# Two small loads on ScalarE's queue, and eight constant products ahead of block 2's column products

## The chip, the cores and the metric

The kernel runs on all 8 cores of one Trainium2 chip. Every core runs the same program on its own inputs, and the cores do not talk to each other. The time is in device microseconds (us) of the slowest core. A core has a matrix engine (PE, with its weight loads PEld), a vector engine (DVE), an activation engine (ACT, also called ScalarE), a slower general engine (POOL) and a queue engine (SP); DMA transfers run on 16 DMA engines that a core has, and an engine that issues one spends some time of its own queue on it. The views of a trace show a granted clock for PE, as a share of its full 2.4 GHz; the other level is 1.2 GHz, 0.50.

## The reference, cut to what matters

One layer of a streaming encoder: RMSNorm, one input projection that feeds an mLSTM memory (4 heads) and a sliding-window attention, an output projection, a squared-ReLU MLP and a gated input embedding.

```python
h = _rmsnorm(x, g_mix)
q_m, k_m, v_m, o_m, i_pre, f_pre, q_a, k_a, v_a = _split_cols(h @ w_in)
h_til, c1, n1, m1 = _mlstm_chunkwise(qm, km, vm, i_pre + b_igate, f_pre + b_fgate, c0, n0, m0, chunk)
h_m = jax.nn.sigmoid(o_m) * _rmsnorm(h_til, g_head...)
o_a = _swa_attention(qb, kb, vb, q_pos, k_pos, attn_sinks)
x = x + jnp.concatenate([h_m, o_a], axis=-1) @ w_out
x = x + jnp.square(jax.nn.relu(_rmsnorm(x, g_mlp) @ w_up)) @ w_down
x = x + jax.nn.sigmoid(_rmsnorm(x, g_ple) @ w_ple_gate) * (p @ w_ple_proj)
```

There are 2048 prompt tokens (256 to a core) and 32 decode tokens, 1024 wide. The memory of a chunk needs that of the chunks before it, so each core also works through the keys and values of seven blocks of 256 earlier tokens.

## The kernel before, in words

Every fp32 product that matters is split: an operand is rounded to a high part by ACT, the rest becomes a low part on DVE, and three products (hi x hi, lo x hi, hi x lo; lines 101 to 103) take the place of one. A plan, a list of steps in one order (`make_plan`), is walked by each engine, which does its own share of every step; semaphores hold the engines together.

The work is cut into sets: the first block of tokens (set 0), the decode tokens (set 1, `SET_DEC`), then block 2, 3 and so on, and the core's own tokens last. For each set PE makes keys and values (`k`, `v`, 24 products each for 128 tokens), the gates, and the "column products" (step `cols`, lines 1104 and 1105): small transposes that turn rows of gate values into columns. They wait for a chain of some 17 short instructions on rows of 4 partitions, on DVE and ACT (step `rows`). Behind them stand the state sums (line 1137), and DVE and ACT take the columns to weigh keys and values (lines 1435, 1455, 859). Only behind that does ACT round the next block's tokens (line 775), and DVE subtract (line 1352).

At the start SP issues all loads in one order: `gains` (16 KB), `x_dec` (the decode tokens, 128 KB in runs of 32 numbers), the first half of the first block (`x_raw_first`), then the weights `kv_raw` in eight pieces of 512 KB with other inputs between. PE first runs 11 constant products (line 1058). Then, for each piece of `kv_raw`, come decode products (line 1065, they take `x_dec` multiplied by `gains`, DVE line 1341) and the products of the first block (step `kv0`). DVE's program has line 1341 ahead of everything else that it does for the first block; the low part of a weight piece (line 1360) also waits for the decode products of that piece, since it overwrites the raw weights.

Of the kernel before, what the change touches and what calls it, by code (L numbers as in the profile page):

```python
# [26 lines left out]
P = 128  # L27
D = 1024
KC = D // P
SEQ, DEC, PAST_LEN = 2048, 32, 1024  # L30
# [47 lines left out]
    gains=[P, 4, KC], g_head=[P, HEADS], gate_bias=[HEADS, 2], sinks=[AH],  # L78
# [30 lines left out]
SET_PRE0, SET_DEC, SET_OWN = 0, 1, SETS - 1  # L109
# [16 lines left out]
def set_of(t):  # L126

    return SET_PRE0 if t < T_DEC else SET_DEC if t == T_DEC else (t + 1) // 2


def x_of_set(s):
    return {SET_PRE0: X_PRE0, SET_DEC: X_SIDE}.get(s, s + 1)
# [12 lines left out]
def first_of_set(t):  # L145
    return t in (0, T_DEC) or t > T_DEC and t % 2 == 1


def last_of_set(t):
    return t in (1, T_DEC) or t > T_DEC and t % 2 == 0  # L150
# [7 lines left out]
def rows_of(t):  # L158
    return DEC if t == T_DEC else P
# [44 lines left out]
Y_POOL = (0, 1)  # L204
Y_ORDER = (2, 0, 4, 6)
KEEP_WARM = 5


def normed(o):
# [87 lines left out]
def steps_of(engine):  # L297

    return [entry[:2] for entry in PLAN if len(entry) == 2 or entry[2] == engine]
# [6 lines left out]
def program(nc, a, o):  # L306
# [6 lines left out]
    def sems(names):  # L313
        return [sem(n) for n in names.split()]
# [4 lines left out]
    k_bank, v_bank, gate_bank, small_bank, work = bank[0], bank[1], bank[4], bank[5], (bank[6], bank[7])  # L319
# [79 lines left out]
    ident, ones = consts[:, 0:P], consts[:, P:2 * P]  # L399
# [6 lines left out]
    x_dec = Place(nc, area.next, SBUF_BYTES)("x_dec", [P, KC, DEC])  # L406
    bc_rows = area("bc_rows", [HEADS, 3, MT])
    gains, g_head, gate_bias = area("gains_sb", [P, 4, KC]), area("g_head_sb", [P, HEADS]), area("gate_bias_sb", [HEADS, 2])
# [31 lines left out]
    const_in, gains_in, late_in, causal_in, x_res_in, p_in, wg_in = sems("const_in gains_in late_in causal_in x_res_in p_in wg_in")  # L440
# [11 lines left out]
    x_dec_in, x_dec_made, dec_read, dec_kept = sems("x_dec_in x_dec_made dec_read dec_kept")  # L452
    kva_ps, kva_sb, qs_ps, qs_sb, kT_ps, kT_sb, o_step = sems("kva_ps kva_sb qs_ps qs_sb kT_ps kT_sb o_step")
    S_ps, soft_v, soft_a, PT_ps, PT_sb, oT_done, oT_hi, oT_lo = sems("scores_ps soft_v soft_a probsT_ps probsT_sb oT_ps oT_hi oT_lo")
# [69 lines left out]
    def cols_of(t):  # L524

        s = set_of(t)
        c = cols_dec if s == SET_DEC else cols[s % 2]
        at = 0 if first_of_set(t) else 12
        return c[:, at:at + 4], c[:, at + 4:at + 5], c[:, at + 8:at + 12], c[:, 24:28]

    def rows_tiles(s):

        return (f_dec[:], i_dec[:], a_dec[:], u_dec[:]) if s == SET_DEC else (f_row[:], i_row[:], a_row[:], u_row[:])
# [7 lines left out]
    def unit(u):  # L541

        j, tile = u % GRP, u // GRP
        if tile < 2:
            return j, slice(tile * P, (tile + 1) * P), P, (P, P), tile
        return j, slice(OWN, MT), DECQ, (WINDOW, DEC), tile
# [50 lines left out]
    def _(sp):  # L597
        def load_x(i, halves=(0, 1)):
            if i == X_SIDE + 1:
                x_done(sp, X_SIDE)  # L600
            elif i == X_SIDE + 2:
                x_done(sp, X_MAIN)
            elif i > X_SIDE:
                x_done(sp, i - 2)
            src = a["x_side"] if i == X_SIDE else a["x_main"] if i in (X_MAIN, X_AGAIN) else a["x_pre"][0 if i == X_PRE0 else i - X_SIDE]
            for half in halves:
                part = slice(half * KC // 2, (half + 1) * KC // 2)
                sp.dma_start(raw_of(i)[:, part, 0:x_width(i)], src[:, part, :]).then_inc(x_loaded(i)[half], 16)
# [11 lines left out]
            sp.dma_start(masks[:], a["masks"][max(s, 1)]).then_inc(mask_in, 16)  # L620


        sp.dma_start(gains[:], a["gains"]).then_inc(gains_in, 16)
        sp.dma_start(x_dec[:], a["x_side"][:, :, 0:DEC]).then_inc(x_dec_in, 16)
        load_x(X_PRE0, (0,))
        load_kv(0)
        load_kv(1)
# [81 lines left out]
    def _(pool):  # L709
        pool.memset(eps[:], EPS).then_inc(eps_made, 1)  # L710
        for step, n in steps_of("pool"):
# [19 lines left out]
            elif step == "qs" and n < 2 or step == "att" and 1 <= n < 2 * GRP - 1:  # L731

                u = n if step == "qs" else n + 1
                j, queries, _, _, _ = unit(u)
                if u == 0:
                    pool.wait_ge(x_sq_made, 2 * X_SIDE + 2)
                if u >= 2:
                    pool.wait_ge(S_ps, u - 1)
                pool.wait_ge(qs_sb, min(u + 1, GRP))
                pool.tensor_copy(q_hi[u % 2][:], qa[:, j, queries]).then_inc(q_split, 1)  # L740
                pool.wait_ge(q_split, 2 * u + 1)
                pool.tensor_tensor(q_lo[u % 2][:], qa[:, j, queries], q_hi[u % 2][:], ALU.subtract).then_inc(q_split, 1)
            elif step == "lo" and n < POOL_SLABS:
                pool.wait_ge(slab_hi_made, n + 1)
                pool.tensor_tensor(slab_lo[n][:], slab_raw[n][:], slab_hi[n][:], ALU.subtract).then_inc(slab_lo_made, 1)
            elif step == "take" and n < O_DOWN:
                i = n - O_UP
                pool.wait_ge(up_relu, i + 1)
                if i >= 2:
                    pool.wait_ge(u_lo_made, i - 1)  # L750
                pool.tensor_tensor(u_full[i % 2][:], t_row[i % 2][:], t_row[i % 2][:], ALU.mult).then_inc(u_full_made, 1)  # L751
            elif step == "y":
                for c in Y_POOL:
                    pool.tensor_scalar(x_now[:, c, :], x_now[:, c, :], gains[:, 3, c:c + 1], None, ALU.mult).then_inc(y_gained, 1)
                pool.wait_ge(norm_rs, 3)
                for k, c in enumerate(Y_POOL):
                    pool.wait_ge(y_gained, k + 1)
                    pool.tensor_tensor(x_now[:, c, :], x_now[:, c, :], rs_now[:], ALU.mult).then_inc(y_pool, 1)

    @block.scalar  # L760
    def _(act):

        act.preload_act_table_set("natural_log_exp_and_others")
        for step, n in steps_of("act"):
            if step in ("x0", "x1"):
                i, slot, w, half = n, slot_of(n), x_width(n), int(step == "x1")
# [35 lines left out]
            elif step == "gates":  # L802

                w = DEC if n == SET_DEC else BLK
                f, i, _, _ = rows_tiles(n)
                if n >= 2:
                    act.wait_ge(cols_done, 1 if n == 2 else n)
# [10 lines left out]
            elif step in ("rows", "rowsA", "rowsB", "rowsC"):  # L818
                s = n
# [4 lines left out]
                f, i, x, _ = rows_tiles(s)  # L824
# [17 lines left out]
            elif step == "vt":  # L842
                t, r = n, rows_of(n)
                _, rs_col, _, _ = cols_of(t)
                if t == T_DEC:
                    act.wait_ge(rs_cols_sb, 2)
# [21 lines left out]
            elif step == "kw_dec" or step == "kw" and n in (T_OWN, T_OWN + 1):  # L868
# [3 lines left out]
                _, rs_col, _, _ = cols_of(t)  # L872
# [33 lines left out]
            elif step == "att":  # L906
                if 2 <= n < UNITS + 2:
                    j, queries, r, _, _ = unit(n - 2)
                    act.wait_ge(oT_done, n - 1)
                    act.activation(mix_hi[1][:, j, queries], oT_ps[:, 0:r], ACT.Copy).then_inc(oT_hi, 1)  # L910
                if n < UNITS:
                    j, _, r, keys, _ = unit(n)
# [79 lines left out]
    def _(pe):  # L992
# [26 lines left out]
        def small_bank_read():  # L1019

            for read, last in in_small_bank.items():
                pe.wait_ge(read, last + 1)

        for step, n in steps_of("pe"):
# [14 lines left out]
            elif step == "gates":  # L1039
                s, i = n, x_of_set(n)  # L1040
# [52 lines left out]
                ins.then_inc(k_ps if step == "k" else v_ps, 1)  # L1093
            elif step == "cols":
                s = n
                pe.wait_ge(row_v, (s + 1) * ROW_V)
                small_bank_read()
                in_small_bank[cols_sb] = s
                for tile in range(1 if s == SET_DEC else 2):
                    at = slice(0, DEC) if s == SET_DEC else slice(tile * P, (tile + 1) * P)  # L1100
                    r = DEC if s == SET_DEC else P
                    f, i, _, _ = rows_tiles(s)
                    for k, row in enumerate((f[:, at], rs_of(s)[0:HEADS, at], i[:, at])):
                        pe.transpose(cols_ps[0:r, 12 * tile + 4 * k:12 * tile + 4 * k + 4], row, ident[0:HEADS, 0:HEADS])  # L1104
# [17 lines left out]
            elif step == "upd":  # L1122
                t, r, s = n, rows_of(n), set_of(n)
# [12 lines left out]
                for h in range(HEADS):  # L1136
                    ins = pe.matmul(acc[:, h, 0:VA], kw[t % 2][0:r, h, :], v_of(t)[0:r, h, :],  # L1137
                                    start=first_of_set(t) and h % 2 == 0, stop=last_of_set(t) and h % 2 == 1)
# [40 lines left out]
            elif step == "att":  # L1179
# [10 lines left out]
                if 2 <= n < UNITS + 2:  # L1190
                    u = n - 2
                    j, _, r, keys, _ = unit(u)
                    values = unit_values(u)
                    pe.wait_ge(PT_sb, u + 1)
                    small_bank_read()
                    in_small_bank[oT_lo] = u
                    for g in range(KVH):
                        for part in (0, 1):
                            ins = pe.matmul(oT_ps[g * HD:(g + 1) * HD, 0:r], values[part](g), probsT[0:keys[part], g, part, 0:r], start=part == 0, stop=part == 1)  # L1199
                    ins.then_inc(oT_done, 1)  # L1200
                if 1 <= n < UNITS + 1:
                    u = n - 1
                    j, _, r, keys, _ = unit(u)
# [112 lines left out]
            elif step == "norm":  # L1316
                if n == 2:

                    for _ in range(KEEP_WARM):
                        pe.matmul(acc_bank[0][:, 0:2 * P], ones, consts[:], start=True, stop=True)  # L1320
# [446 lines left out]
```

## Time and profile before

| | us |
|---|---|
| median of three runs | 598.8 (598.04 to 619.38) |
| the profiled execution | 599.32 |
| span of its slowest core (core 4) | 597.5 |
| spans of its other cores | 591.8 to 595.2 |
| PE busy on core 4 | 580.5 (97%) |
| DVE, ACT, POOL busy | 368.0, 281.0, 109.1 |
| chain that ended last: PE, DVE, DMA | 92%, 4%, 2% |

The profiled execution stands 1.8 us above the span of its slowest core and 0.5 us above the median. Since PE is busy nearly all the time, time is lost in two ways: in the short stretches in which PE has nothing to do, and in the stretches in which its clock is at the lower level. A page of averages shows neither; the waits, the timeline and the windows with the granted clock do.

### The profile page before, as it was taken

What the parts mean: (1) busy time and instruction counts of PE and PEld (TensorE: products, weight loads), DVE (VectorE), ACT (ScalarE), POOL (GpSimd) and SP (SyncE); (2) the same over time, 40 slices, a digit from 0 to 9 for tenths busy, and PEclk for the clock granted to TensorE, in tenths of its full rate; (3) what the DMA queues carried; (4) which work ended last, traced back from release to release, by engine and by line L of the source; (5) the groups of instructions that cost most, each with busy time, mean ns of one, the idle gap of its engine ahead of it and who ended that gap; (6) DMA issues with size and microseconds to landing.
All of it is one profiled execution on the core that took longest, in us unless ns stands there. A gap on an engine that the chain in (4) does not pass through costs nothing.

```text
span 597.5 us, 10170 instructions; the slowest of 8 cores (591.8 to 597.5 us)
## 1 busy us (share of the span) xinstructions
PE 580.5 (97%) x3975; PEld 519.4 (87%) x3975; DVE 368.0 (62%) x728; ACT 281.0 (47%) x539; POOL 109.1 (18%) x115
## 2 busy tenths in 40 slices
PE   6999999999999999999999999999999999999994
PEld 4678987878787878789879899999999999999994
DVE  2567477675777676735353449599788454455464
ACT  3856554243544244312275457465555444343663
POOL 0302031312040203000003325222222000010013
PEclk9899998999999999999999999999999999999998
DMA  7950543020202020202207306365555555555501
GB/s 188 308 168 2 159 120 119 1 72 1 72 2 72 0 72 2 72 1 96 73 1 244 129 19 256 118 231 182 194 183 178 181 182 195 182 178 181 173 1 71
DMA packets 25703, 69.91 MB, mean 117 GB/s; under 512 B 3788, under 2 KB 10612, under 8 KB 24760
## 3 DMA queue, kind: packets, MB, share of 16 engines
q1 hardware_dynamic: 25656, 69.26, 34.6%
q8 instruction: 32, 0.52, 0.4%
q14 instruction: 15, 0.12, 0.1%
HBM read 67.49 MB, written 1.86 MB: 116 GB/s over the span
## 4 chain that ended last, share of the span: by engine, by line
PE 92%; DVE 4%; DMA 2%; ACT 1%; issue 1%; SPq 0%; DVEq 0%; ACTq 0%
PE bank L101 25%; PE bank L103 25%; PE bank L102 25%; PE state_sums L1137 3%; DMA kv_raw<-w_kv 2%; PE bank L1199 1%; PE bank L1052 1%; PE bank L1053 1%; PE bank L1037 1%; PE bank L1210 1%; PE bank L1013 1%; PE bank L1104 1%; PE state_sums L1065 1%; PE bank L1259 1%; DVE group_lo L1360 1%
## 5 line engine op out<-in xcount | busy, mean ns | idle before, releaser
L1601 DVE TENSOR_TENSOR slab_lo<-slab_raw,slab_hi 128x1024 fp32r<-128x1024 f32 x76 | 105.0, 1397 | 16.0 <-ACT slab_hi L953 15.9
L101 PE MATMUL bank<-kv_hi,x_hi 128*128 128x512 f32 x256 | 106.3, 415 | 0.7 <-DVE kv_lo L1360 0.7
L953 ACT ACTIVATE slab_hi<-slab_raw 128x1024 fp32r<-128x1024 f32 x82 | 85.4, 1055 | 43.4 <-DMA slab_raw<-slabs 43.3
L103 PE MATMUL bank<-kv_hi,x_lo 128*128 128x512 f32 x256 | 102.3, 400 | 0.0
L102 PE MATMUL bank<-kv_lo,x_hi 128*128 128x512 f32 x256 | 102.2, 399 | 0.0
L101 PE MATMUL bank<-h_hi,slab_hi 128*128 128x260 f32 x320 | 90.6, 283 | 0.0
L103 PE MATMUL bank<-h_hi,slab_lo 128*128 128x260 f32 x320 | 90.3, 282 | 0.0
L102 PE MATMUL bank<-h_lo,slab_hi 128*128 128x260 f32 x320 | 90.2, 282 | 0.0
L103 PE MATMUL bank<-u_hi,slab_lo 128*128 128x260 f32 x256 | 72.3, 283 | 0.0
L101 PE MATMUL bank<-u_hi,slab_hi 128*128 128x260 f32 x256 | 72.3, 282 | 0.0
L102 PE MATMUL bank<-u_lo,slab_hi 128*128 128x260 f32 x256 | 72.1, 282 | 0.0
L720 POOL TENSOR_TENSOR x_sq<-x_sq 128x512 f32<-128x512 f32 (+1 forms) x28 | 38.7, 1382 | 136.1 <-ACT x_sq L780 112.5
L101 PEld LDWEIGHTS bank<-kv_hi,x_hi 128*128 128x128 f32 x256 | 49.1, 192 | 13.9 <-issue 3.5
L101 PEld LDWEIGHTS bank<-h_hi,slab_hi 128*128 128x128 f32 x320 | 60.1, 188 | 0.1
L103 PEld LDWEIGHTS bank<-h_hi,slab_lo 128*128 128x128 f32 x320 | 60.1, 188 | 0.0
L102 PEld LDWEIGHTS bank<-h_lo,slab_hi 128*128 128x128 f32 x320 | 60.1, 188 | 0.1
L103 PEld LDWEIGHTS bank<-kv_hi,x_lo 128*128 128x128 f32 x256 | 49.0, 191 | 11.8
L102 PEld LDWEIGHTS bank<-kv_lo,x_hi 128*128 128x128 f32 x256 | 49.2, 192 | 10.2
L101 PEld LDWEIGHTS bank<-u_hi,slab_hi 128*128 128x128 f32 x256 | 48.2, 188 | 0.0
L103 PEld LDWEIGHTS bank<-u_hi,slab_lo 128*128 128x128 f32 x256 | 48.1, 188 | 0.0
L102 PEld LDWEIGHTS bank<-u_lo,slab_hi 128*128 128x128 f32 x256 | 48.1, 188 | 0.0
L751 POOL TENSOR_TENSOR u_full<-t_row 128x260 f32<-128x260 f32 x32 | 23.2, 726 | 67.8 <-DVE t_row L1628 67.8
(360 smaller groups left out, 1111.4 us busy)
## 6 DMA issues: line engine op xcount, KB each, us to landing
slab_raw<-slabs SPq DMA_DIRECT2D x82, 512.0 KB, 4.5
group_raw<-w_group SPq DMA_DIRECT2D x6, 1024.0 KB, 8.2
x_raw<-x_pre SPq DMA_DIRECT2D x12, 512.0 KB, 5.2
kv_raw<-w_kv SPq DMA_DIRECT2D x8, 512.0 KB, 11.5
x_raw_main<-x_main SPq DMA_DIRECT2D x2, 520.0 KB, 16.5
x_raw<-x_main SPq DMA_DIRECT2D x2, 520.0 KB, 3.9
x_now<-x_main SPq DMA_DIRECT2D x1, 1040.0 KB, 8.8
y<-x_now SPq DMA_DIRECT2D x4, 260.0 KB, 2.4
```

The costliest lines, as they stand in the source:

```text
L101: pe.matmul(out, w_hi, x_hi, start=first, stop=False)
L102: pe.matmul(out, w_hi, x_lo, start=False, stop=False)
L103: return pe.matmul(out, w_lo, x_hi, start=False, stop=last)
L720: pool.tensor_tensor(at[:, to:to + many, :], at[:, to:to + many, :], at[:, add:add + many, :], ALU.add).then_inc(x_summed, 1)
L751: pool.tensor_tensor(u_full[i % 2][:], t_row[i % 2][:], t_row[i % 2][:], ALU.mult).then_inc(u_full_made, 1)
L953: act.activation(slab_hi[n % RING][:], slab_raw[n % RING][:], ACT.Copy).then_inc(slab_hi_made, 1)
L1013: ins = pe.matmul(out[:], q[d, :], keys_of[d, k], start=n == 0, stop=n == 2)
L1037: ins = pe.matmul(ms_ps[:, 0:w], ones, sq_of(n)[:, c, :], start=c == 0, stop=c == many - 1)
L1052: pe.matmul(gate_bank[:, 0:w], w_gate[:, c, :], x_hi[slot_of(i)][:, c, 0:w], start=c == 0, stop=False)
L1053: ins = pe.matmul(gate_bank[:, 0:w], w_gate[:, c, :], x_lo[slot_of(i)][:, c, 0:w], start=False, stop=c == KC - 1)
L1137: ins = pe.matmul(acc[:, h, 0:VA], kw[t % 2][0:r, h, :], v_of(t)[0:r, h, :], start=first_of_set(t) and h % 2 == 0, stop=last_of_set(t) and ...
L1601: dve.tensor_tensor(slab_lo[n % RING][:], slab_raw[n % RING][:], slab_hi[n % RING][:], ALU.subtract).then_inc(slab_lo_made, 1)
```

## The change

Two DMA issues leave SP's queue and stand now on ACT's, behind its table load. On PE, eight plain products of the identity with itself (128 x 128, into a scratch bank that the next writer starts anew) stand ahead of the column products of set 2, behind those of the decode set.

```diff
+COLS_WARM = 8
...
-        sp.dma_start(gains[:], a["gains"]).then_inc(gains_in, 16)
-        sp.dma_start(x_dec[:], a["x_side"][:, :, 0:DEC]).then_inc(x_dec_in, 16)
         load_x(X_PRE0, (0,))
...
         act.preload_act_table_set("natural_log_exp_and_others")
+        act.dma_start(gains[:], a["gains"]).then_inc(gains_in, 16)
+        act.dma_start(x_dec[:], a["x_side"][:, :, 0:DEC]).then_inc(x_dec_in, 16)
...
             elif step == "cols":
                 s = n
+                if s == SET_DEC + 1:
+                    pe.wait_ge(soft_v, 2)
+                    for _ in range(COLS_WARM):
+                        pe.matmul(work[0][:, 0:P], ident, ident, start=True, stop=True)
                 pe.wait_ge(row_v, (s + 1) * ROW_V)
```

The first rows of SP's queue, before (each DMA is written as target, source and shape):

```order
L623 DMA gains_sb<-gains 128x32
L624 DMA x_dec<-x_side 128x8x32
L608 DMA x_raw_first<-x_pre 128x1024
L612 DMA kv_raw<-w_kv 128x1024 x2
L608 DMA x_raw_first<-x_pre 128x1024
L612 DMA kv_raw<-w_kv 128x1024
```

The rows of lines 623 and 624 are the two that leave this queue.

The first rows of ACT's queue now (line numbers are higher by one here, by five further down):

```order
L762 ACT_TABLE_LOAD
L763 DMA gains_sb<-gains 128x32
L764 DMA x_dec<-x_side 128x8x32
L776 ACTIVATE x_hi_68<-x_raw_first 128x4x256 [waits x_in0a]
L818 ACTIVATE kv_hi<-kv_raw,gains_sb 128x1024 [waits kv_in0,gains_in]
```

Two transfers have moved from the head of SP's queue to behind ACT's table load; SP's first issue is now the first half of the first block, and the rest of its order is as it was.

PE's queue between the column products of the decode set and those of set 2, now (before, the same rows stood there without the two of line 1100):

```order
L1109 MATMUL bank<-consts_sb,f_dec 32x4 [waits cols_sb,rs_cols_sb,ms_sb,row_v]
L1109 MATMUL bank<-consts_sb,rs_side 32x4
L1109 MATMUL bank<-consts_sb,i_dec 32x4
L1110 MATMUL bank<-w_diag,consts_sb 128x4
L1100 MATMUL bank<-consts_sb 128x128 [waits soft_v]
L1100 MATMUL bank<-consts_sb 128x128 x7
L1109 MATMUL bank<-consts_sb,f_row 128x4 [waits cols_sb,rs_cols_sb,ms_sb,row_v]
```

The eight products stand in front of the wait on `row_v`, the semaphore of set 2's chain of rows, and nothing else has moved on PE.

## Rows read from the trace of the kernel before

**Rows 1.** All cores: span, mean granted clock of TensorE.

```profile
core 1: 595.1 us, clock 0.992
core 4: 597.5 us, clock 0.986
```

**Rows 2.** Timeline, core 4, start: start us, us, engine, line, operation [idle before <-releaser].

```profile
0.72 1.28 ACT L763 ACT_TABLE_LOAD   x1 [0.72 <-PEq L1741]
0.72 0.39 SPq L623 DMA_DIRECT2D gains_sb<-gains  x1
1.17 0.68 SPq L624 DMA_DIRECT2D x_dec<-x_side  x1
1.41 7.74 PE L1058 MATMUL bank<-x_sq_side 128*128 128x256 f32 x22 [1.41 <-DVE x_sq_side L1332]
1.89 0.64 SPq L608 DMA_DIRECT2D x_raw_first<-x_pre  x1
5.74 0.43 DVE L1341 TENSOR_TENSOR x_dec<-x_dec,gains_sb 128x256 f32<-128x256 f32 x1 [3.75 <-DMA x_dec<-x_side]
9.65 1.06 ACT L775 ACTIVATE x_hi<-x_raw_first 128x1024 fp32r<-128x1024 f32 x1 [7.65 <-DMA x_raw_first<-x_pre]
10.74 1.23 DVE L1352 TENSOR_TENSOR x_lo<-x_raw_first,x_hi 128x1024 fp32r<-128x1024 f32 x1 [4.58 <-ACT x_hi L775]
12.13 0.64 PE L1065 MATMUL state_sums<-kv_raw,x_dec 128*32 128x256 f32 x8 [2.99 <-DMA kv_raw<-w_kv]
13.34 2.52 DVE L1360 SCALAR_TENSOR_TENSOR kv_lo<-kv_raw,gains_sb,kv_hi 128x1024 fp32r<-128x1024 f32 x2 [1.37 <-ACT kv_hi L817]
14.77 0.76 PE L101 MATMUL bank<-kv_hi,x_hi 128*128 128x512 f32 x1 [0.72 <-DVE kv_lo L1360]
...
19.83 1.14 ACT L817 ACTIVATE kv_hi<-kv_raw,gains_sb 128x1024 fp32r<-128x1024 f32 x1
```

**Rows 3.** DMA, core 4: packets from 2.5 to 4.5 us; x_dec's issue-to-landing.

```profile
DMA packets 1038, 0.19 MB, mean 93 GB/s; under 512 B 1024, under 2 KB 1024, under 8 KB 1038
...
x_dec<-x_side SPq DMA_DIRECT2D x1, 128.0 KB, 4.4
```

**Rows 4.** Windows, core 4: stretch, length, busy of PE, PEld, DVE, ACT, POOL, PEclk, DMA.

```profile
14.00:20.00 6.00, 5.28 (x16) 3.80 (x12) 2.99 (x3) 4.64 (x6) 0.94 (x1) 0.50 1.03 328
100.00:105.00 5.00, 5.00 (x21) 4.16 (x21) 3.95 (x7) 4.02 (x5) 2.18 (x2) 0.50 0.01 3
```

**Rows 5.** The same view, core 3 at the start, core 1 at block 2.

```profile
13.00:20.00 7.00, 6.44 (x33) 4.52 (x32) 5.07 (x4) 6.71 (x11) 2.83 (x2) 1.00 1.02 348
...
96.00:106.00 10.00, 8.60 (x56) 7.04 (x55) 8.12 (x16) 5.17 (x7) 3.48 (x3) 1.00 0.01 2
```

**Rows 6.** Timeline, PE: first block's first product and its last column product (core 3), the latter (core 4).

```profile
13.56 0.47 PE L101 MATMUL bank<-kv_hi,x_hi 128*128 128x512 f32 x1 [0.56 <-DVE kv_lo L1360]
49.67 0.36 PE L1105 MATMUL bank<-w_diag,consts_sb 4*128 4x4 f32 x2
...
53.56 0.36 PE L1105 MATMUL bank<-w_diag,consts_sb 4*128 4x4 f32 x2
```

**Rows 7.** Timeline, core 4, block 2: decode columns, set 2's columns, the next gates, state sums.

```profile
96.81 0.36 PE L1105 MATMUL bank<-w_diag,consts_sb 4*128 4x4 f32 x2
98.54 0.19 PE L1104 MATMUL bank<-consts_sb,f_row 4*128 4x4 f32 x1 [1.38 <-DVE cols_dec L1433]
109.90 0.28 PE L1052 MATMUL bank<-x_hi,w_gate 128*128 128x256 f32 x1
111.79 1.06 PE L1137 MATMUL state_sums<-v_tile,k_weighted 128*128 128x129 f32 x8
```

**Rows 8.** Timeline, core 1, the same place: set 2's columns, DVE's read of scores, the next gates.

```profile
98.13 0.19 PE L1104 MATMUL bank<-consts_sb,f_row 4*128 4x4 f32 x1 [1.40 <-DVE cols_dec L1433]
106.90 0.73 DVE L1528 SCALAR_TENSOR_TENSOR soft<-negdist,bank 128x256 f32<-128x256 f32 x2
107.74 0.35 PE L1052 MATMUL bank<-x_hi,w_gate 128*128 128x256 f32 x1 [1.18 <-issue]
```

## The prediction

> **What bounds the kernel now.** I read the cores first, then PE's waits, then the timeline around the two places that the change touches, and then the granted clock there. The slowest core sets the time: core 4 with 597.5 us, while core 1 has 595.1 [rows 1]. PE works without a pause nearly everywhere, so a change can only win in a pause or in a stretch of low clock. Core 4 has two such places, and the change goes to both.
>
> The first is the start. PE's 11 constant products end at 9.15 us, the first decode products begin at 12.13, when a weight piece has landed, and the products of the first block at 14.77 [rows 2]. From 14 to 20 us the clock is at 0.50, the 1.2 GHz level [rows 4]. On core 3 the block's products begin at 13.56 and the clock stays at 1.00 [rows 5, 6]. From the block's first product to its last column product core 3 takes 49.67 - 13.56 = 36.1 us, core 4 takes 53.56 - 14.77 = 38.8 [rows 2, 6]. So the low stretch costs core 4 about 2.7 us.
>
> The second is block 2. PE is idle for 1.38 us between the decode set's column products and set 2's, and from 100 to 105 us the clock is at 0.50 again [rows 4, 7]. Core 1 has the same wait (1.40 us) and keeps the full clock [rows 5, 8]. That difference is smaller than the clock alone suggests: from set 2's first column product to the next gates core 4 takes 109.90 - 98.54 = 11.4 us, core 1 takes 107.74 - 98.13 = 9.6 [rows 7, 8], and core 1 sat idle for 1.18 us at the end of it, since the gates' bank comes free only when DVE has read the scores in it, at 106.90 + 0.73 = 107.63 [rows 8]. That reader stands behind ACT's and DVE's work on the next tokens, which stands behind set 2's columns. So at full clock this stretch is set by the chain columns, ACT, DVE, gates, and a full clock is worth 11.4 - 9.6 = 1.8 us, no more.
>
> **The change, part by part.**
>
> The eight products. Each is 128 x 128 by 128 columns in fp32. The nearest row at full clock is four state sums of 129 columns: 8 records in 1.06 us, each shown as 0.28 or less and starting 0.11 after the one before [rows 7]. Eight products make 16 records, 16 x 0.11 = 1.8 us. PE is free for them at about 97.0 (the decode columns start at 96.81 and take 0.36 to their modelled end), so they end at 98.8, and set 2's columns, ready at 98.54, come 0.3 us late [rows 7]. Behind them hangs the chain to the gates, so the 0.3 us is paid in full where the clock is up. The range of this price is 0 (a core whose wait is longer) to 3.6 - 1.4 = 2.2 us, were the clock already at 0.50 there and each product twice as long. I take 0.3, because core 4's clock is up until after 98.54. In return PE works through the wait. I expect the clock to hold, as it did on core 1 with the same wait and nothing in it. On core 4 that is 1.8 - 0.3 = 1.5, say 1.4 us won; on core 1 it is 0.3 us lost.
>
> The two loads, SP's side. `gains` takes SP from 0.72 and `x_dec` from 1.17; the first half of the block is issued at 1.89 [rows 2]. Without the two it goes at 0.72, 1.17 us earlier, and all that SP issues behind it can too. What this is worth has no row, so bounds. The lower end is 0: the same bytes still pass the same 16 engines before the first weight piece is complete. The upper end is 2.0 us: from 2.5 to 4.5 us the engines carried 1024 packets under 512 B, which are `x_dec`'s runs, and only 14 larger ones [rows 3]. I take 1.2, the issue time, since the queue's order is what certainly shifts. The Trainium skill has a rule that speaks for the low side, in "DMA: Bandwidth & Descriptors", section "Issuing engines are not separate DMA queues": issuing from several engines saves only the sequencer's time. By it the term would end at 1.2 us, by the row of packets at 2.0, and the sum would differ by 0.8 us.
>
> The two loads, ACT's side. ACT is free of its table load at 2.00, issues `gains` (0.39) and `x_dec` (0.68), and has nothing to do until the block lands, at 9.65 before and perhaps 8.5 then [rows 2]: the issues cost ACT nothing. `x_dec` goes out at about 2.45 and with its 4.4 us lands near 6.9 [rows 2, 3]. DVE's line 1341 waits for it, and behind that on DVE stand the low part of the tokens (1.23) and of the first weights (2.52 / 2 = 1.26), and then PE's first block. For the block to begin at 14.77 - 1.2 = 13.57, `x_dec` must be there by 13.57 - 0.43 - 1.23 - 1.26 = 10.65 [rows 2]. So 3.7 us of cover, if it travels as fast beside the big loads as it did ahead of them.
>
> The low clock at the start. With the block at 13.57 core 4 stands where core 3 stood, which kept its clock; its price goes down by something from 0 to 2.7 us. Eight cores each have a chance to keep the low stretch and the slowest counts, so I take 0.7.
>
> Sum for core 4: 597.5 - 1.4 - 1.2 - 0.7 = 594.2. Core 1 by the same terms: 595.1 + 0.3 - 1.2 - 0.7 = 593.5, so core 4 still decides. The profiled execution stood 1.8 us over its span, which gives 596.0, and 0.5 above the median of the runs shown: **595.5 us**, range of this case 593.3 (loads worth 2.0, low clock gone on most cores) to 597.0.
>
> **Rivals.**
>
> (a) *x_dec lands late, and the kernel is slower.* On ACT's queue `x_dec` does not go ahead of the big loads any more but beside them. It is 1024 packets, 64 to each of the 16 engines [rows 3]; a 512 KB piece is 128 packets of 4 KB, 8 to an engine. If an engine takes one packet of each queue in turn, `x_dec` is complete only after some 64 big packets: the block's two halves, four weight pieces, the gate weights and the constants. That is about when the fourth weight piece is taken up, at 19.83 before, 18.6 now [rows 2]. The block would begin at 18.6 + 0.43 + 1.23 + 1.26 = 21.5 in place of 14.77: 6.7 us later on every core, with the low clock as before. 597.5 + 6.7 - 1.4 = 602.8, and as a median 604.1 us. It decides from a landing at 14.77 + 1.4 - 2.92 = 13.25 on: earlier, the gain of block 2 is still larger. For it speaks the number of small packets; against it that an engine served them at about 30 ns each when alone (2 us over 64) [rows 3]. The Trainium skill ("DMA: Bandwidth & Descriptors", section "Queues, rings and completion order") says that an engine goes round its queues packet by packet, where a packet holds typically 9 to 17 descriptors. No row here shows two load queues at once; with such packets `x_dec` would need some five turns and be in time.
>
> (b) *One of the two edits does nothing.* Either the first weight piece is bound by what the engines carry and lands as before: 597.5 - 1.4 = 596.1, as a median 597.4. Or the eight products do not hold the clock and cost their 0.3 us: 597.5 - 1.9 + 0.3 = 595.9, as a median 597.2. For the first speaks that the big loads keep the DMA engines busy from then on, 1.03 of their time between 14 and 20 us [rows 4]; for the second, that cores with the same wait differ in their clock, so the wait is not all that decides [rows 4, 5].
>
> **How the numbers follow.** The forecast case has a chance of 0.48, (a) 0.27, (b) 0.25. The predicted time is the forecast's. The range goes from 593.3 to the full price of (a), 604.0: without (a) more than a quarter would be left out. A change of 2% would be 12 us, which is about what a measurement of this kernel tells from no change; no case reaches 586.8 or 610.8. Only a landing of `x_dec` far behind the fourth weight piece could pass the upper one: faster 0.01, same 0.97, slower 0.02.
>
> **What would show it.** `x_dec`'s multiplication on DVE (5.74 before) should start near 7, and ahead of 10.65; near 19 means (a). The wait of the first decode products should end near 10.9 rather than 12.13; if at 12, (b). In block 2, 16 records should fill the wait, set 2's columns start about 2.0 us behind the decode set's last, the clock stay at 1.00 on every core through 95 to 106 us, and the gates still wait about 1 us for DVE. My sum is wrong if the clock falls all the same, or if the low stretch at the start stays as long on the slowest core.

## The result, and the profile after

The changed kernel takes **604.43 us** (604.18 to 605.46 in six runs) where the kernel before, run beside it, takes 599.19: a ratio of **1.0093, interval 1.0079 to 1.0107**. One run of the kernel before, at 619.38, fell in a slower state and does not count in the ratio. The changed kernel is slower by 5.2 us. The forecast was 595.5 and its range ended at 604.0, so the time lies just outside; the rival (a), `x_dec` late, had been priced at 604.1, which is 0.1 beyond the end of the range that was meant to take it in.

The cores of the profiled execution after the change, with the mean granted clock (answers to [rows 1]):

```profile
core 4: 598.2 us, clock 0.989
core 5: 602.7 us, clock 0.985
```

Now core 5 is the slowest. PE's longest waits there, with the total, the number and the longest in us:

```profile
PE state_sums L1066 <- DVE x_dec L1346: 8.5, 1, 8.5
PE bank L1053 <- issue: 2.2, 2, 1.2
PE bank L101 <- DVE kv_lo L1365: 1.6, 1, 1.6
```

The first is the one to see. Before, this place showed a wait for a weight piece (2.99 us ahead of PE's line 1065, [rows 2]); now the decode products wait 8.5 us for the multiplication of `x_dec`. The timeline of core 5's start (start us, us, engine, line, operation, idle before with its releaser) shows why:

```profile
0.72 0.39 SPq L609 DMA_DIRECT2D x_raw_first<-x_pre  x1
0.72 1.28 ACT L762 ACT_TABLE_LOAD   x1 [0.72 <-PEq L1746]
0.76 0.39 ACTq L763 DMA_DIRECT2D gains_sb<-gains  x1
1.18 0.62 ACTq L764 DMA_DIRECT2D x_dec<-x_side  x1
8.71 1.06 ACT L776 ACTIVATE x_hi<-x_raw_first 128x1024 fp32r<-128x1024 f32 x1 [6.70 <-DMA x_raw_first<-x_pre]
10.05 1.15 ACT L818 ACTIVATE kv_hi<-kv_raw,gains_sb 128x1024 fp32r<-128x1024 f32 x1 [0.29 <-DMA kv_raw<-w_kv]
16.14 0.43 DVE L1346 TENSOR_TENSOR x_dec<-x_dec,gains_sb 128x256 f32<-128x256 f32 x1 [14.15 <-DMA x_dec<-x_side]
16.48 1.22 DVE L1357 TENSOR_TENSOR x_lo<-x_raw_first,x_hi 128x1024 fp32r<-128x1024 f32 x1
16.62 1.93 PE L1066 MATMUL state_sums<-kv_raw,x_dec 128*32 128x256 f32 x16 [8.54 <-DVE x_dec L1346]
20.14 0.76 PE L101 MATMUL bank<-kv_hi,x_hi 128*128 128x512 f32 x1 [1.58 <-DVE kv_lo L1365]
```

`x_dec` was issued 0.01 us later than before, and multiplied at 16.14 instead of 5.74 [rows 2]. The tokens and the first weights were rounded by 11.20, and then DVE and PE stood before a transfer of 128 KB. The block begins at 20.14, against 14.77. The loads from 2 to 16.1 us, by queue (packets, MB, share of the 16 engines), and the two loads' time from issue to landing:

```profile
q1 hardware_dynamic: 1158, 3.53, 86.7%
q10 hardware_dynamic: 1184, 0.15, 6.7%
...
x_dec<-x_side ACTq DMA_DIRECT2D x1, 128.0 KB, 14.8
gains_sb<-gains ACTq DMA_DIRECT2D x1, 16.0 KB, 8.1
```

The queue q10 is ACT's and q1 is SP's. By the time `x_dec` is taken up, q1 has moved almost the same **number** of packets, 1158 against 1184, and 24 times the bytes. On the eight cores q1 has moved 1135 to 1278 by then, against 1184. `x_dec` took 4.4 us before [rows 3] and takes 14.8. Within this stretch the two queues do not keep step, though. From 8 to 10 us on core 5:

```profile
q1 hardware_dynamic: 148, 0.54, 76.8%
q10 hardware_dynamic: 487, 0.06, 19.7%
```

Before 8 us it is 224 against 186 and behind 10 us 786 against 511. So the totals come out nearly even, but a strict turn of one packet each is not what the trace shows.

The clock of core 5 (stretch, length, busy of PE, PEld, DVE, ACT, POOL, granted clock, DMA; answers to [rows 4, 5]):

```profile
9.00:16.00 7.00, 0.00 (x0) 0.00 (x0) 0.00 (x0) 4.65 (x5) 0.00 (x0) 0.69 1.00 352
16.00:21.00 5.00, 2.79 (x18) 1.39 (x19) 4.79 (x4) 4.11 (x7) 3.22 (x2) 0.50 1.04 298
97.00:113.00 16.00, 16.00 (x95) 13.30 (x94) 12.26 (x27) 6.00 (x9) 2.94 (x2) 1.00 0.13 49
```

In the idle stretch the clock falls (0.69 in the mean from 9 to 16 us), and it is at 0.50 when PE's work comes. In block 2 it now stays at 1.00, and so it does on all eight cores. The timeline there, with the decode set's last column products, the eight products and set 2's first column product (answers to [rows 7]):

```profile
58.59 0.25 PE L1110 MATMUL bank<-w_diag,consts_sb 4*128 4x4 f32 x1
...
103.41 0.36 PE L1110 MATMUL bank<-w_diag,consts_sb 4*128 4x4 f32 x2
103.70 2.05 PE L1100 MATMUL bank<-consts_sb 128*128 128x128 f32 x16
105.68 0.22 PE L1109 MATMUL bank<-consts_sb,f_row 4*128 4x4 f32 x1
...
131.97 0.36 PE L1110 MATMUL bank<-w_diag,consts_sb 4*128 4x4 f32 x2
```

Line 1110 marks the end of each set's columns (58.59 is the first block's, 103.41 the decode set's, 131.97 that of set 3, which is block 3), so the way can be cut into pieces and laid beside core 4 before, the slowest core then [rows 1, 2, 6, 7]:

| stretch, us | before, core 4 | after, core 5 | difference |
|---|---|---|---|
| start to the first block's products | 14.77 | 20.14 | +5.4 |
| to the block's last column product | 38.79 | 38.45 | -0.3 |
| to the decode set's | 43.25 | 44.82 | +1.6 |
| to set 3's | 29.6 | 28.56 | -1.1 |
| to the end | 471.0 | 470.7 | -0.3 |
| span | 597.5 | 602.7 | +5.2 |

The late load costs more than the whole difference, and block 2 gives 1.1 us back. The third line is mostly two short pauses of core 5: 0.66 us ahead of line 1014 and 0.82 ahead of line 1038, which waits for POOL's squares of the next block. The second is not a mark of the late start alone: core 7 has it too (0.83), the latest core, 2, has 0.28, and core 0 of the run with the products alone (below) has 0.77 although its block begins at 15.29. What brings these pauses stays open.

### The profile page after: what moved, and what is told of

Its sections match the earlier page's. It is cut to its first block, busy times and chain, and to the rows that moved or that the text cites. A ratio compares the mean times of both kernels' runs of the same rounds, so it can differ in the third digit from the quotient of the medians.

```text
span 602.7 us, 10202 instructions; the slowest of 8 cores (597.8 to 602.7 us)
## 1 busy us (share of the span) xinstructions
PE 578.8 (96%) x3991; PEld 518.2 (86%) x3991; DVE 369.6 (61%) x728; ACT 278.3 (46%) x539; POOL 110.4 (18%) x115
## 3 DMA queue, kind: packets, MB, share of 16 engines
q10 hardware_dynamic: 1184, 0.15, 0.2%
## 4 chain that ended last, share of the span: by engine, by line
PE 90%; DMA 4%; DVE 2%; ACT 2%; POOL 1%; issue 1%; DVEq 0%; POOLq 0%
PE bank L101 25%; PE bank L103 24%; PE bank L102 24%; PE state_sums L1142 2%; DMA x_dec<-x_side 2%; DMA group_raw<-w_group 1%; PE bank L1204 1%; PE bank L1038 1%; PE bank L1053 1%; PE bank L1054 1%; PE bank L1215 1%; POOL x_sq L719 1%; PE state_sums L1066 1%; PE bank L1014 1%; PE bank L1109 1%
## 5 line engine op out<-in xcount | busy, mean ns | idle before, releaser
L719 POOL TENSOR_TENSOR x_sq<-x_sq 128x512 f32<-128x512 f32 (+1 forms) x28 | 40.2, 1436 | 134.0 <-ACT x_sq L781 111.4
L101 PEld LDWEIGHTS bank<-kv_hi,x_hi 128*128 128x128 f32 x256 | 48.7, 190 | 14.8 <-issue 4.5
## 6 DMA issues: line engine op xcount, KB each, us to landing
x_raw_main<-x_main SPq DMA_DIRECT2D x2, 520.0 KB, 16.1
```

Of the source, the lines that this page charges most:

```text
L101: pe.matmul(out, w_hi, x_hi, start=first, stop=False)
L719: pool.tensor_tensor(at[:, to:to + many, :], at[:, to:to + many, :], at[:, add:add + many, :], ALU.add).then_inc(x_summed, 1)
```

## The experiments

The experiments ran on other chips than the two kernels above, most of them on one where the kernel before takes 610.1 to 610.5 us. There the granted clock of every traced kernel falls late in the span, by core to between 0.81 and 0.94 from 400 to 470 us. In this stretch on core 7, the kernel before on the first chip, and the second timing with 17 constant products (below) on the second:

```profile
400.00:470.00 70.00, 70.00 (x587) 70.00 (x586) 55.37 (x72) 34.15 (x48) 16.93 (x23) 1.00 0.56 186
```

```profile
400.00:470.00 70.00, 70.00 (x527) 70.00 (x527) 52.21 (x68) 31.31 (x46) 16.76 (x23) 0.81 0.49 164
```

So times are compared by their ratio to the kernel before on the same chip, and the mechanism by the marks of the first 130 us.

**The two loads alone.** The changed kernel without the eight products.

```diff
-                if s == SET_DEC + 1:
-                    pe.wait_ge(soft_v, 2)
-                    for _ in range(COLS_WARM):
-                        pe.matmul(work[0][:, 0:P], ident, ident, start=True, stop=True)
```

> The changed kernel without the eight products: only the two loads on ACT's queue. Theory A (the loss is the late decode tokens: on each DMA engine the two load queues take turns, one packet each, so 64 small packets per engine wait for about 64 of the big ones): the decode tokens land between 14 and 16.6 us on the eight cores as in the changed kernel, the first block starts at 17 to 20.7 us, and the time is 604 to 605.5, the products being worth between +0.5 and -1.1 us. Rival P (the products cost a good part of the loss): below 602.

Measured: 616.02 against 610.1, ratio 1.0102 (1.0087 to 1.0117). The first block begins at 18.7 to 20.5 us. In block 2 the wait is back on core 4, and the low clock behind it:

```profile
102.66 0.19 PE L1105 MATMUL bank<-consts_sb,f_row 4*128 4x4 f32 x1 [1.81 <-DVE cols_dec L1434]
...
103.00:110.00 7.00, 7.00 (x30) 6.00 (x30) 5.37 (x9) 4.47 (x5) 2.83 (x2) 0.51 0.01 4
```

Within the intervals this is the ratio of the whole change (1.0093), so the loads carry the whole loss.

**The eight products alone.** The kernel before with the products.

```diff
+                if s == SET_DEC + 1:
+                    pe.wait_ge(soft_v, 2)
+                    for _ in range(COLS_WARM):
+                        pe.matmul(work[0][:, 0:P], ident, ident, start=True, stop=True)
```

> The kernel before with the eight products alone, both loads on SP again. Theory A: 598.0 to 599.7; the stretch from the decode set's last column product to that of the next-but-one set is 28.5 us on every core (28.0 to 29.6 before), the clock there stays at 1.00, and the first block starts at 13.5 to 14.8 us as before. Rival P: 601 or more.

Measured: 610.22, ratio 1.0001 (0.9991 to 1.0011). All eight cores hold 1.00 in block 2; core 4:

```profile
97.00:110.00 13.00, 11.84 (x80) 10.08 (x79) 10.59 (x20) 5.38 (x10) 6.67 (x7) 1.00 0.01 2
```

From the decode set's last column product to set 3's it is 28.53 to 28.56 us on every core. In the kernel before, on the first chip, it is 27.97 to 28.53 on seven cores and 29.64 on core 4. So the products cap the worst case and charge the others up to 0.6; on the whole nothing can be measured.

**Fewer, larger packets.** The changed kernel, with the decode tokens as a contiguous input of their own: the same bytes in 128 packets of 1 KB, on the same queue at the same place.

```diff
-        act.dma_start(x_dec[:], a["x_side"][:, :, 0:DEC]).then_inc(x_dec_in, 16)
+        act.dma_start(x_dec[:], a["x_decode"]).then_inc(x_dec_in, 16)
...
-        x_pre=pre, x_side=np.concatenate([turned(sample), turned(window)], axis=2),
+        x_pre=pre, x_decode=turned(sample), x_side=np.concatenate([turned(sample), turned(window)], axis=2),
```

> The changed kernel, but the decode tokens come from an input of their own that lies in memory as the tile does: the same 128 KB on the same queue in 128 packets of 1 KB, 8 to an engine, in place of 1024 packets of 128 B. Theory A: they need 8 turns behind the 8 of the gains and land near 10 us, the first block starts near 13, 5 to 7 us sooner than in the changed kernel, and the time is 596 to 598. Rival B (ACT's transfers are late for their place behind SP's bytes or behind ACT's own queue, whatever their packets): they land at 14 to 16 and the time stays at 604.

Measured: 609.55, ratio 0.9997 (0.9988 to 1.0005); the loss is gone, but the gain that was expected with it (596 to 598 on the first chip, some 0.995 to 0.998) did not come. The first block begins at 12.8 to 14.9 us, 5.7 sooner in the mean than in the changed kernel. The timeline of core 3:

```profile
9.66 1.15 ACT L818 ACTIVATE kv_hi<-kv_raw,gains_sb 128x1024 fp32r<-128x1024 f32 x1 [2.17 <-DMA kv_raw<-w_kv]
...
9.88 0.42 DVE L1346 TENSOR_TENSOR x_dec<-x_dec,gains_sb 128x256 f32<-128x256 f32 x1 [7.90 <-DMA x_dec<-x_decode]
...
12.78 0.47 PE L101 MATMUL bank<-kv_hi,x_hi 128*128 128x512 f32 x1 [0.85 <-DVE kv_lo L1365]
```

ACT takes up the first weight piece at 9.66 and DVE takes up `x_dec` 0.22 us later. That order fits the count: an engine has 8 packets of the gains and 8 of `x_dec` in one queue, and 8 of the first half and 8 of the first weight piece in the other. The totals do not, strictly: when `x_dec` is taken up, SP's queue has moved 447 to 535 packets on the eight cores, ACT's 288. In 128 packets the 128 KB of `x_dec` are taken up when SP's queue has moved 1.7 to 2.0 MB, in 1024 when it has moved 3.4 to 4.0 MB. Neither the bytes nor the queue makes the loss by itself, since both are unchanged here and the loss is gone. The place beside the big loads still costs something: 8.6 us from issue to landing on core 3, against 4.4 for the 1024 packets ahead of them [rows 3].

**Twice the packets.** The changed kernel, with `x_dec` in two halves of 16 tokens each: 2048 packets of 64 B.

```diff
-        act.dma_start(x_dec[:], a["x_side"][:, :, 0:DEC]).then_inc(x_dec_in, 16)
+        for half in (slice(0, DEC // 2), slice(DEC // 2, DEC)):
+            act.dma_start(x_dec[:, :, half], a["x_side"][:, :, half]).then_inc(x_dec_in, 16)
```

> The changed kernel with the decode tokens loaded as two halves, 2048 packets of 64 B, 128 to an engine, the same bytes. Theory A: they need twice the turns and land at 26 to 30 us, the first block starts at 29 to 33, and the time is 613 to 618. Rival B: the bytes are the same, they land near 16 and the time is 604 to 605.

Measured (one run): 628.05 against 610.1. On core 0 the multiplication starts at 30.06, and from 2 to 30.1 us the queues have again moved nearly as many packets as each other:

```profile
30.06 0.43 DVE L1347 TENSOR_TENSOR x_dec<-x_dec,gains_sb 128x256 f32<-128x256 f32 x1 [28.08 <-DMA x_dec<-x_side]
...
q1 hardware_dynamic: 2253, 7.55, 89.9%
q10 hardware_dynamic: 2224, 0.15, 5.4%
```

Core 0 is the latest here. On the eight cores the same bytes in 128, 1024 and 2048 packets are multiplied at 9.9 to 11.7, 14.2 to 16.7 and 25.6 to 30.1 us.

**Only the gains on ACT's queue.** `x_dec` goes back to the head of SP's queue, in its old form; the products stay.

```diff
+        sp.dma_start(x_dec[:], a["x_side"][:, :, 0:DEC]).then_inc(x_dec_in, 16)
...
-        act.dma_start(x_dec[:], a["x_side"][:, :, 0:DEC]).then_inc(x_dec_in, 16)
```

> The changed kernel with x_dec's load back at the head of SP's queue, in its old form of 1024 packets; only the gains stay on ACT's queue, and the eight products stay. Theory A (packets of two load queues are taken one for one, so only the 1024 small packets of x_dec lose): x_dec is multiplied near 6 us again, the gains' 128 packets are there in time, the first block begins at 13.5 to 15 us, the loss is gone, ratio to the kernel before 0.997 to 1.001. Rival C (any load on ACT's queue in the first microseconds is late, or holds up ACT): the first block still begins at 16 us or later and the ratio is 1.003 to 1.01.

Measured: 609.47 against 610.15, ratio 0.9986 (0.9975 to 0.9996). On core 0:

```profile
5.93 0.43 DVE L1346 TENSOR_TENSOR x_dec<-x_dec,gains_sb 128x256 f32<-128x256 f32 x1 [3.94 <-DMA x_dec<-x_side]
```

The block begins at 13.3 to 15.0 us. A load on ACT's queue is not late in itself: the gains took 2.1 us there on core 0, beside `x_dec` at the head of SP's queue. What loses is 1024 packets beside the big loads; the same packets ahead of them, in SP's queue, do not.

**Large packets on SP's queue.** The kernel before with the contiguous input, all else as it was.

```diff
-        sp.dma_start(x_dec[:], a["x_side"][:, :, 0:DEC]).then_inc(x_dec_in, 16)
+        sp.dma_start(x_dec[:], a["x_decode"]).then_inc(x_dec_in, 16)
```

> The kernel before with x_dec read from a contiguous input of its own, 128 packets of 1 KB, still on SP's queue behind the gains; no products. If the 1024 small packets held up the big loads while they had the engines to themselves (the upper bound of 2.0 us in the prediction), x_dec lands 1.5 to 2.5 us sooner and the first block's halves and weight pieces come 0.5 to 2 us sooner, so the block begins near 13 to 14 us instead of 13.6 to 15.3: ratio 0.996 to 0.999. If the weight piece is bound by what the engines carry, it begins as before and the ratio is 1.000 within 0.001.

Measured: 609.53, ratio 0.9992 (0.9978 to 1.0006): unclear between the two expectations. Core 3 here, then core 3 with the products alone, whose start is that of the kernel before:

```profile
4.72 0.43 DVE L1341 TENSOR_TENSOR x_dec<-x_dec,gains_sb 128x256 f32<-128x256 f32 x1 [2.74 <-DMA x_dec<-x_decode]
...
10.96 1.15 ACT L817 ACTIVATE kv_hi<-kv_raw,gains_sb 128x1024 fp32r<-128x1024 f32 x1 [0.66 <-DMA kv_raw<-w_kv]
```

```profile
5.66 0.43 DVE L1346 TENSOR_TENSOR x_dec<-x_dec,gains_sb 128x256 f32<-128x256 f32 x1 [3.68 <-DMA x_dec<-x_side]
...
11.71 2.38 ACT L818 ACTIVATE kv_hi<-kv_raw,gains_sb 128x1024 fp32r<-128x1024 f32 x2 [1.47 <-DMA kv_raw<-w_kv]
```

`x_dec` is there 0.94 us sooner (expected 1.5 to 2.5), the weight piece 0.75, and the block begins 1.2 us sooner in the mean of the cores (13.44 against 14.61; the kernel before has 14.26 on the first chip). That does not show as a gain in the time.

**Six products, not eight**, on top of the large packets on ACT's queue.

```diff
-COLS_WARM = 8
+COLS_WARM = 6
```

> The kernel with x_dec in 128 packets of 1 KB on ACT's queue, with six constant products in block 2 instead of eight. Eight take 2.05 us and hold set 2's columns up by 0.54 us over the wait of 1.73; six should take 12/16 of that, 1.54 us, and end just before the rows. Theory: the clock stays at 1.00 in block 2 on all cores and the stretch from the decode set's last column product to the third set's comes down from 28.5 to about 28.0 us; ratio to before 0.998 to 1.000. Rival: the clock falls again in block 2 on some cores, and there the stretch is 28.2 to 29.6.

Measured: 609.38, ratio 0.9984 (0.9973 to 0.9994). Core 0, where set 2's columns come 1.83 us behind the decode set's (2.27 with eight products, 1.73 on core 4 before), and the clock on core 4:

```profile
96.42 1.60 PE L1100 MATMUL bank<-consts_sb 128*128 128x128 f32 x12
...
97.96 0.22 PE L1109 MATMUL bank<-consts_sb,f_row 4*128 4x4 f32 x1
```

```profile
98.00:103.00 5.00, 5.00 (x17) 3.92 (x16) 4.19 (x3) 2.73 (x3) 3.34 (x3) 0.66 0.01 2
```

Both expectations hold in part: six cores keep the clock, with stretches of 28.11 to 28.39 us instead of 28.55; cores 2 and 4 lose it and have 28.52 and 28.53. No core is worse off than with eight.

**Longer constant products at the start**, on top of the six products and the large packets. First 14 in place of 11:

```diff
-START_WARM = 11
+START_WARM = 14
```

> The kernel with x_dec in 128 packets of 1 KB on ACT's queue and six products in block 2, and at the start 14 constant products instead of 11: 28 records instead of 22, at 0.35 us each 2.1 us longer, so that they end at 9.9 to 11.6 us and not at 7.8 to 9.3. If the pause between them and the first decode products (10.4 to 12.1) is what lowers the clock at the start, the low stretch goes or shortens on most cores, and the way from the first block's first product to its last column product comes down from 36.1 to 38.5 us towards 36.1 on all; where the decode products are held up, the block begins up to 1 us later. On the whole 0.5 to 2 us less than with 11. Rival: the clock falls all the same, and the later start costs 0 to 1 us.

Measured: 608.92, ratio 0.9973 (0.9960 to 0.9985). Core 4 and core 5: the constant products, the first decode products, the clock behind them.

```profile
1.41 9.15 PE L1059 MATMUL bank<-x_sq_side 128*128 128x256 f32 x28 [1.41 <-DVE x_sq_side L1337]
12.23 1.19 PE L1066 MATMUL state_sums<-kv_raw,x_dec 128*32 128x256 f32 x16 [1.68 <-DVE x_dec L1346]
...
14.00:20.00 6.00, 5.34 (x12) 3.79 (x12) 2.84 (x3) 5.70 (x8) 2.32 (x2) 0.50 1.01 326
```

```profile
1.41 9.33 PE L1059 MATMUL bank<-x_sq_side 128*128 128x256 f32 x28 [1.41 <-DVE x_sq_side L1337]
11.01 1.36 PE L1066 MATMUL state_sums<-kv_raw,x_dec 128*32 128x256 f32 x16 [0.28 <-DVE x_dec L1346]
...
14.00:20.00 6.00, 6.00 (x35) 4.08 (x37) 3.29 (x3) 5.79 (x12) 3.38 (x2) 1.00 1.02 336
```

Core 4 was idle for 1.68 us ahead of the decode products and runs at the lower level from 14 to 20 us; core 5 was idle for 0.28 and runs at 1.00. Five cores, idle for 0 to 1.4 us there, keep the clock and take 36.1 to 36.2 us from the block's first product to its last column product; three, idle for 1.7 to 2.4, do not and take 38.1 to 39.0. The pause does not decide by itself: in the run with six products and 11 constant ones, core 4 was idle for 1.36 us and its clock fell, while core 1, idle for 1.55, kept it. Core 4 there:

```profile
10.01 0.64 PE L1066 MATMUL state_sums<-kv_raw,x_dec 128*32 128x256 f32 x8 [1.36 <-DVE x_dec L1346]
...
14.00:17.00 3.00, 3.00 (x13) 2.11 (x15) 1.44 (x2) 2.74 (x4) 0.49 (x1) 0.63 1.07 341
```

Then 17 in place of 11, timed twice:

```diff
-START_WARM = 11
+START_WARM = 17
```

> The kernel with x_dec in 128 packets of 1 KB on ACT's queue and six products in block 2, with 17 constant products at the start: 34 records, so that they end at about 10.8 to 12.5 us. With 14, the cores whose first decode products came 0 to 1.4 us behind the constant ones kept the full clock at the start (36.1 to 36.2 us from the first block to its last column product), those with 1.7 to 2.4 us did not (38.1 to 39.0). If that pause is what lowers the clock, 17 leave at most one core with 38 us or more, and the ratio to before is 0.994 to 0.997. Rival: the decode products are held up as much as the clock gives back, and the ratio is 0.997 to 0.999.

> The kernel with 17 constant products at the start, 128 packets of 1 KB on ACT's queue and six products in block 2, once more, since its first timing gave no interval (medians 611.96 against 614.61 for the kernel before, a ratio of 0.9957). Theory: ratio 0.994 to 0.997, with at least six cores at 36.1 us from the first block to its last column product. Rival: 0.997 to 0.999, the same as with 14 constant products.

The first timing was on a third chip, where the runs give no interval: medians 611.96 against 614.61. Seven cores took 36.1 to 36.2 us there; core 6, idle for 1.98 us, took 37.6. The second: 607.39 against 610.53, **ratio 0.9951 (0.9934 to 0.9968)**. Core 4 again:

```profile
1.41 10.21 PE L1059 MATMUL bank<-x_sq_side 128*128 128x256 f32 x34 [1.41 <-DVE x_sq_side L1337]
...
12.26 0.64 PE L1066 MATMUL state_sums<-kv_raw,x_dec 128*32 128x256 f32 x8 [0.64 <-DVE x_dec L1346]
...
14.00:20.00 6.00, 5.32 (x28) 3.84 (x29) 4.54 (x4) 5.72 (x8) 2.15 (x2) 1.00 1.02 330
```

All eight cores now take 36.1 to 36.2 us, and the block begins as early as with 11 (13.64 us in the mean, against 13.56). By these ratios this version is faster than both kernels; it holds three edits, the large packets, the six products and the longer start.

**Only the longer start**, the kernel before with 14 constant products, on the third chip.

> The kernel before, with nothing changed but 14 constant products at the start in place of 11; loads and block 2 as before. Theory: the pause at the start shortens by 2.1 us on every core (from 1.5 to 3.5 us to 0 to 1.4 us), so most cores keep the clock there and gain 1.5 to 2.5 us; block 2's low stretch stays. Ratio 0.996 to 0.998. Rival: the slowest cores are those whose weights land late, whose pause stays above 1.5 us, and the ratio is 0.999 to 1.000.

Measured: 614.71 against 614.61, no interval; the medians are even, where the theory had 0.996 to 0.998. Six cores take 36.1 to 36.6 us, two 38.0 and 38.1, as expected, but one of the six was idle for 1.92 us and kept its clock. What this edit is worth by itself stays open, and so does why cores with nearly the same pause differ.

## Why the prediction was wrong, step by step

**The step that failed** is the landing on ACT's side: `x_dec` "with its 4.4 us lands near 6.9", with 3.7 us of cover. The duration was taken from a row in which the load had the engines to itself [rows 3] and used for a place where a second queue had work for them. It was multiplied at 14.2 to 16.7 us, on core 5 at 16.14, so the block began 5.4 us later instead of 1.2 sooner. The condition was named ("if it travels as fast beside the big loads as it did ahead of them"), the mechanism was worked out under (a), and it got 0.27 where the forecast got 0.48. The argument that weighed against it, about 30 ns a packet when alone, says nothing of what passes in between: on core 5 1158 packets of the other queue moved 3.53 MB in the meantime.

The Trainium skill ("DMA: Bandwidth & Descriptors", section "Queues, rings and completion order") has the round by packets, with typically 9 to 17 descriptors in one; the prediction concluded that `x_dec` "would need some five turns and be in time". What the views here count as packets are single stretches of 64 B to 4 KB, several of which may make one turn. So the conclusion did not follow: if a turn of SP's queue holds as many of them as a turn of ACT's, five turns of some 13 (an estimate from the page's 9 to 17) let as many big ones pass as 64 turns of one. Nearly even totals (1158 against 1184, 2253 against 2224) fit both, so the size of a turn stays open. The Trainium skill, in the same page's section "Issuing engines are not separate DMA queues", says that issuing from several engines saves only sequencer time. SP did save its 1.17 us; but beside the big loads `x_dec` also landed 10 us later than ahead of them.

**The price of (a)** came out in sum and not term by term, and that the sum fits is luck. The landing was priced with the fourth weight piece, at 18.6. On core 5 ACT took up the third piece at 15.46 and the fourth at 19.40, and `x_dec` was multiplied at 16.14; its small packets had run ahead from 8 to 10 us. Also ACT's issues stood at 0.76 and 1.18, beside the table load, not behind it at 2.00. The block came 5.4 us late on the slowest core instead of 6.7; block 2 gave 1.1 and not 1.4; and the 1.6 us with the two short pauses was in no sum.

**SP's side** was right in direction and its size too low. In the one traced execution of each kernel the first half was taken up 0.9 us sooner on core 5, 0.9 to 3.9 over the cores and 2.1 in the mean; the first weight piece 1.3 to 3.1, in the mean 2.0. The term was 1.2, and 2.0 its bound. Nothing could use it, since DVE stood at line 1346.

**The eight products.** That the clock holds with them, on every core, was right, and with it rival (b)'s second half fell. Their size was off: 16 records took 2.05 us where 1.8 was worked out from 0.11 apiece, so set 2's columns followed the decode set's 2.27 us later instead of 1.73: 0.54 late, not 0.3. On core 4 the gain was 1.1 and not 1.4, on cores 1 and 6 the loss 0.56 and not 0.3.

**The low clock at the start.** The term of 0.7 us rested on the block starting sooner. It started later, and the way to the block's last column product gave 0.3 us on the slowest core; all eight cores of the changed kernel took 37.5 to 38.7 us for it, so none kept the full clock. When the block starts does not set the clock by itself: core 4 with 17 constant products keeps it although its block begins at 14.68, nearly as late as the 14.77 of before [rows 2]. The idle time ahead of the decode products goes with the clock better, but not without exception: one core kept its clock after 1.92 us, and one lost it after 1.36.

**The chances.** The time stayed within 2%, which had 0.97; inside that band the sign was wrong.

## What to carry to other kernels

Before moving a load to another engine's queue, count its packets, not only its bytes: beside a queue of large packets `x_dec` landed after about as many of them as it had small ones. Here the same bytes were in time ahead of the big loads in the same queue, or laid out contiguously for fewer packets. A duration read from a row holds for the neighbours that the load had in that row. Where a low clock and a late start come together, try the idle time ahead of them first: with large packets and six products, constant products up to the first real ones took the ratio from 0.9984 to 0.9951, while neither edit of the change gained by itself.

## What the runs showed of the hardware that I had not expected

- Beside a queue of large packets, 1024 and 2048 small ones were landed and taken up when the other queue had moved about as many: 1158 against 1184 packets and 2253 against 2224, with 3.53 and 7.55 MB against 0.15. They were not served one for one all the way (487 against 148 from 8 to 10 us), and 128 packets of 1 KB (288 with the gains) were taken up when it had moved 447 to 535. The small ones took 6.7% and 5.4% of the engines' time and were themselves slowed from 4.4 to 14.8 us.
- ACT issued its DMAs at 0.76 us, 0.04 after its table load had begun and 1.24 before it ended.
- The second chip granted 0.81 to 0.94 from 400 to 470 us, by core, where the first granted 1.00 to both kernels. From set 3's columns to the end its cores took 475.6 to 484.0 us in the run of the loads alone, where those of the first chip took 470.7 to 471.2 with both kernels: gains of 1 us in the first 130 us are small beside that.
